# A decoder layer's opening with the shift as a bias, late modulation work deferred, and ten unread products

### What is the reference?

```python
SEQ, D_MODEL = 2048, 1024        # per core
def reference(x, c, ...):
    sc = silu(c)
    mod = sc @ ada_w + ada_b                         # 6 vectors of 1024
    shift_m, scale_m, gate_m, shift_f, scale_f, gate_f = split(mod, 6)
    h = x * (1.0 + scale_m) + shift_m
    z = h @ w_in                                     # 7 groups of 512 columns
    cg, xin, bg, q, k, v, g = z
    y_conv = bg * short_conv(cg * xin, conv_w)       # causal, 3 taps
    r = groupnorm(retention(rotary(q), rotary(k), v))  # 4 heads, chunks of 128
    mix = concat([y_conv, silu(g) * r]) @ w_out
    x = layernorm(ALPHA * x + gate_m * mix)
    h = x * (1.0 + scale_f) + shift_f
    ff = (silu(h @ w_gate) * (h @ w_up)) @ w_down    # 2816 wide
    return layernorm(ALPHA * x + gate_f * ff)
```

### Which lines change?

The first token block's c1 is computed from x times scale alone, held in the second modulation buffer (`hT[1]`). The shift's part of it is computed as 64 products with one column each (the shift split into two bf16 parts), and is added as a bias when ScalarE evacuates c1. The first `w_in` block is loaded ahead of the two shift blocks of the modulation weights, and in one piece. Ten products of 512 columns, whose result nothing reads, stand between the bias products and the second part of the convolution. The third late modulation product moves from iteration 3 to iteration 4, the later ones are spread up to iteration 8 and so are their loads; the modulation of the third x block, convolution parts of later blocks, and loads of a gate row and of a rotary table move to later iterations. At the end GpSimd's additions for rows 13 and 14 change places with the roots of rows 14 and 15.

```diff
 # fillers()
-    for n in (2, 3):
-        c = conv(4 + n)
-        F[n] = [[c[0]] + x(2, 4 * n - 8, 4 * n - 7), ada(n - 1) + x(2, 4 * n - 7, 4 * n - 5), [c[1]] + x(2, 4 * n - 5, 4 * n - 4), [c[2]]]
-    c = conv(8) + conv(9) + conv(10) + conv(11)
-    F[4] = [[c[0]], [], [c[1]] + ada(3), []]
-    F[5] = [[c[2]], [], [c[3]] + ada(4), [c[4]]]
-    F[6] = [[c[5]], [], [c[6]] + ada(5), []]
-    F[7] = [[c[7]], [], [c[8]] + ada(6), [c[9]]]
-    F[8] = [[c[10]] + x(3, 0, 2), x(3, 2, 4), [c[11]] + ada(7), [("c1", 12)]]
-    F[8][2] = [c[11]] + x(3, 4, 8) + ada(7)
+    c = conv(6)
+    F[2] = [[c[0]], ada(1), [c[1]], [c[2]]]
+    c = conv(7)
+    F[3] = [[c[0]] + x(2, 0, 1), x(2, 1, 2), [c[1]] + x(2, 2, 4), [c[2]]]
+    F[4] = [ada(2) + x(2, 4, 6), x(2, 6, 8), [("c1", 8)], []]
+    F[5] = [[("c2", 8)], [], [("c3", 8)] + ada(3), [("c1", 9)]]
+    F[6] = [[("c2", 9)], [], [("c3", 9)] + ada(4), []]
+    F[7] = [[("c1", 10)], [], [("c2", 10)] + ada(5), [("c3", 10)]]
+    F[8] = [[("c1", 11)] + x(3, 0, 2), ada(6) + x(3, 2, 4), [("c2", 11)] + x(3, 4, 8) + ada(7), [("c3", 11), ("c1", 12)]]
...
 # TensorE, the opening
-            for i in range(4):
+            for i in range(3):
                 e.wait_ge(d_ada[2 + i], 16)
                 mod_columns(adab[i], (4, 4, 5, 6)[i], (0, 4, 0, 0)[i])
-            for half in range(2):
-                e.wait_ge((d_win[0], s["d_win0b"])[half], 16)
-                e.wait_ge(s["act_h"], 2 * half + 2)
-                e.wait_ge(s["dve_h"], 2 * half + 2)
-                for cc in range(4):
-                    for kc in range(4 * half, 4 * half + 4):
-                        ins = e.matmul(ps[cc], lhsT=win[:, 0, kc, cc * 128:(cc + 1) * 128], rhs=hT[0][:, kc, :],
-                                       start=(kc == 0), stop=(kc == 7))
-                    if half == 1:
-                        ins.then_inc(s["pe_c1"], 1)
+            e.wait_ge(d_win[0], 16)
+            e.wait_ge(s["act_hu"], 4)
+            e.wait_ge(s["dve_hu"], 4)
+            for cc in range(4):
+                for kc in range(8):
+                    ins = e.matmul(ps[cc], lhsT=win[:, 0, kc, cc * 128:(cc + 1) * 128], rhs=hT[1][:, kc, :],
+                                   start=(kc == 0), stop=(kc == 7))
+                ins.then_inc(s["pe_c1"], 1)
+            e.wait_ge(d_ada[5], 16)
+            mod_columns(adab[3], 6, 0)
+            e.wait_ge(s["dve_sh"], 2)
+            for cc in range(4):
+                for kc in range(8):
+                    for part in range(2):
+                        ins = e.matmul(ps[7][:, cc:cc + 1], lhsT=win[:, 0, kc, cc * 128:(cc + 1) * 128], rhs=sh2[:, kc, part:part + 1],
+                                       start=(kc == 0 and part == 0), stop=(kc == 7 and part == 1))
+            ins.then_inc(s["pe_b1"], 1)
+
+            for _ in range(10):
+                e.matmul(ps[4], lhsT=win[:, 0, 0, 0:128], rhs=win[:, 0, 1, :], start=True, stop=True)
+            e.wait_ge(s["act_h"], 4)
+            e.wait_ge(s["dve_h"], 4)
+            e.wait_ge(s["dve_b1"], 1)
             e.wait_ge(d_win[1], 16)
             for cc in range(4):
                 proj_conv(1, cc, 4 + cc).then_inc(s["pe_c2"], 1)
...
 # ScalarE
+            e.wait_ge(s["dve_mod"], 1)
+            e.wait_ge(d_x[0], 16)
+            for dc in range(4):
+                e.activation(out=hT[1][:, dc, :], in_=xblk[:, dc, :], func=AF.Copy, scale=modT[:, 8 + dc:9 + dc]).then_inc(s["act_hu"], 1)
             for dc in (0, 1, 4, 5):
                 e.wait_ge(s["dve_mod"], 2 if dc < 4 else 3)
                 h_mod(0, dc)
+            e.wait_ge(s["dve_b1"], 1)
             for cc in range(4):
                 e.wait_ge(s["pe_c1"], cc + 1)
-                e.activation(out=Cs4[cc], in_=ps[cc], func=AF.Copy).then_inc(s["act_cs"], 1)
+                e.activation(out=Cs4[cc], in_=ps[cc], func=AF.Identity, bias=b1[:, cc:cc + 1], scale=one1[:, 0:1]).then_inc(s["act_cs"], 1)
...
 # VectorE
+            for dc in range(4, 8):
+                e.tensor_scalar(out=hT[1][:, dc, :], in0=xblk[:, dc, :], scalar1=modT[:, 8 + dc:9 + dc], scalar2=None,
+                                op0=ALU.mult).then_inc(s["dve_hu"], 1)
...
+                if half == 1:
+                    e.tensor_scalar(out=sh2[:, :, 0], in0=modT[:, 0:8], scalar1=1.0, scalar2=None, op0=ALU.mult).then_inc(s["dve_sh"], 1)
+                    e.wait_ge(s["dve_sh"], 1)
+                    e.tensor_tensor(out=sh2[:, :, 1], in0=modT[:, 0:8], in1=sh2[:, :, 0], op=ALU.subtract).then_inc(s["dve_sh"], 1)
                 h_mod(0, 4 * half + 2)
                 h_mod(0, 4 * half + 3)
+            e.wait_ge(s["pe_b1"], 1)
+            e.tensor_scalar(out=b1, in0=ps[7][:, 0:4], scalar1=1.0, scalar2=None, op0=ALU.mult).then_inc(s["dve_b1"], 1)
...
 # GpSimd: order of the first loads, the late modulation loads, the end
             x_load(0)
+            win_load(0)
             for i in range(2, 4):
                 ada_load(adab[i], d_ada[2 + i], ADA_FIRST[i])
-            e.dma_start(out=win[:, 0, 0:4, :], in_=win_d[:, 0, 0:4, :]).then_inc(d_win[0], 16)
-            e.dma_start(out=win[:, 0, 4:8, :], in_=win_d[:, 0, 4:8, :]).then_inc(s["d_win0b"], 16)
             for j in range(1, 4):
                 win_load(j)
...
-                if n < 7:
-                    e.wait_ge(s["pe_ada"], 4 + n)
-                    ada_load(adal[(n + 1) % 2], d_ada[(n + 1) % 2], ADA_LATER[n + 1])
+                if n in (1, 2, 4, 5, 6, 7):
+                    j = n + 1 if n < 3 else n
+                    e.wait_ge(s["pe_ada"], 4 + j - 1)
+                    ada_load(adal[j % 2], d_ada[j % 2], ADA_LATER[j])
...
-                    if n == NT - 1:
+                    if n == NT - 2:
                         affine_x2(n - 1)
                     rstd_row(n, l2[n % 2], s["dve_mv2"], s["pl_ve2"], s["pl_rstd2"], s["act_x2"])
-                    if 1 <= n < NT - 1:
+                    if 1 <= n and n != NT - 2:
                         affine_x2(n - 1)
...
 # SyncE
-            e.wait_ge(d_win[0], 16)
+            e.wait_ge(d_win[1], 16)
             e.dma_start(out=identb, in_=identb_d).then_inc(s["d_idb"], 16)
...
-            e.dma_start(out=G_f, in_=adabg_d[1:2, :].partition_broadcast(128)[:, 0, :]).then_inc(s["d_gate1"], 16)
-            e.wait_ge(s["dve_rb"], 8)
-            e.dma_start(out=rope[0].rearrange("p a b -> p (a b)"), in_=rope_d[2]).then_inc(d_rope[0], 16)
             for n in range(3, NT):
...
+                if n == 6:
+                    e.dma_start(out=G_f, in_=adabg_d[1:2, :].partition_broadcast(128)[:, 0, :]).then_inc(s["d_gate1"], 16)
+                    e.wait_ge(s["dve_rb"], 8)
+                    e.dma_start(out=rope[0].rearrange("p a b -> p (a b)"), in_=rope_d[2]).then_inc(d_rope[0], 16)
```

More of the change, by code:

```diff
@@ L100, in filler_banks @@
     B = {("c1", 4): 0}
-    B.update({("ada", j): j + 1 for j in range(3)})
+    B.update({("ada", j): j + 1 for j in range(2)})
     B.update({("h2", g): (2, 3, 2, 3, 0, 1, 2, 3)[g] for g in range(8)})
@@ L228, in build @@
     eps1 = A.alloc([1], F32)
+    one1 = A.alloc([1], F32)
     modT = A.alloc([32], F32)
     mod2 = A.alloc([16], F32)
+    sh2 = A.alloc([8, 2], BF16)
+    b1 = A.alloc([4], F32)
     G_m = A.alloc([D], F32)
@@ L304, in build @@
         "d_xt0 d_xt1 d_wgu0 d_wgu1 d_wgu2 d_wgu3 d_wgu4 d_wgu5 d_wgu6 d_out0 d_out1 d_out2 d_out3 d_wd0 d_wd1 "
[1 row of a table removed]
-        "pe_ada pe_qk pe_vg pe_c1 pe_c2 pe_c3 pe_trqk pe_S pe_r pe_T pe_try pe_out pe_h2 pe_gu pe_dn "
-        "act_sc act_h act_v act_sg act_yT act_cs act_qkT act_u16 act_rn act_x1 act_h2 act_si act_x2 "
-        "dve_z dve_mod dve_h dve_ada dve_m2 dve_rb dve_u dve_pm dve_yv dve_yc dve_bn dve_mv dve_u32a "
[1 row of a table added]
+        "pe_ada pe_b1 pe_qk pe_vg pe_c1 pe_c2 pe_c3 pe_trqk pe_S pe_r pe_T pe_try pe_out pe_h2 pe_gu pe_dn "
+        "act_sc act_hu act_h act_v act_sg act_yT act_cs act_qkT act_u16 act_rn act_x1 act_h2 act_si act_x2 "
+        "dve_z dve_mod dve_hu dve_sh dve_b1 dve_h dve_ada dve_m2 dve_rb dve_u dve_pm dve_yv dve_yc dve_bn dve_mv dve_u32a "
         "dve_res dve_bn1 dve_mv1 dve_nmr1 dve_lng dve_lnb dve_a dve_dn dve_bn2 dve_mv2 dve_lng2 dve_last "
@@ L458, in fill @@
                     e.wait_ge(s["dve_rb"], 4)
-                if it in (("ada", 0), ("ada", 1), ("ada", 2)):
+                if it in (("ada", 0), ("ada", 1)):
                     e.wait_ge(s["act_sg"], it[1] + 2)
@@ L592, in _ @@
                         e.wait_ge(s["act_sg"], 4)
-                        e.wait_ge(s["dve_ada"], 3)
+                        e.wait_ge(s["dve_ada"], 2)
                     proj_tok(n, 0, s["pe_qk"])
@@ L859, in _ @@
             e.memset(U32, 0.0)
+            e.memset(one1, 1.0)
             e.memset(zero2, 0.0).then_inc(s["dve_z"], 1)
@@ L871, in h_mod @@
                 e.wait_ge(d_x[0], 16 * (tb + 1))
+                if tb == 1 and dc == 4:
+                    e.wait_ge(s["pe_c1"], 4)
```

### What does the profiler show before the change?

One profiled execution on the slowest core, in us unless ns is written; L12 is line 12 of the kernel. 1 busy time (PEld: TensorE's weight loads), 2 busy tenths in 40 slices (PEclk: granted clock), 3 DMA queues, 4 the chain that ended last, 5 costly groups with the idle time before them and its releaser, 6 DMA issues.

```text
span 830.3 us, 12685 instructions; the slowest of 8 cores (826.0 to 830.3 us)
## 1 busy us (share of the span) xinstructions
PE 767.1 (92%) x4232; PEld 380.1 (46%) x4232; DVE 438.6 (53%) x745; ACT 222.9 (27%) x392; POOL 275.3 (33%) x302
## 2 busy tenths in 40 slices
PE   0098989999999999999999999999999999999993
PEld 0033445544554555545544444444444444444661
DVE  0137354675787765475489833212124422278866
ACT  1111353436334465514431100111110011122321
POOL 2012244755655543111044300121210024344755
PEclk9999998999999999999999999999999999999997
DMA  8999989550202552355366500242421026434212
GB/s 149 197 177 217 175 243 197 122 137 5 76 21 77 137 119 77 82 120 124 57 144 154 134 1 0 77 99 54 99 55 25 1 77 151 78 77 127 93 74 113
DMA packets 19934, 85.96 MB, mean 104 GB/s; under 512 B 2464, under 2 KB 2720, under 8 KB 17056
## 3 DMA queue, kind: packets, MB, share of 16 engines
q0 software_dynamic: 8496, 43.52, 29.9%
q1 hardware_dynamic: 11376, 41.64, 14.7%
HBM read 116.08 MB, written 8.39 MB: 150 GB/s over the span
## 4 chain that ended last, share of the span: by engine, by line
PE 82%; DMA 9%; issue 3%; DVE 2%; POOL 2%; ACT 1%; DVEq 0%; POOLq 0%; ACTq 0%
PE ps L624 37%; PE ps L651 18%; PE ps L382 8%; PE ps L438 6%; PE ps L373 6%; DMA arena<-ada_w_l 6%; DMA arena<-x_l 4%; PE ps L390 2%; PE ps L445 2%; PE ps L507 1%; PE ps L481 1%; POOL arena L1238 1%; PE ps L547 0%; PE ps L549 0%; PE ps L533 0%
## 5 line engine op out<-in xcount | busy, mean ns | idle before, releaser
L624 PE MATMUL ps<-arena 128*128 128x512 bf16 (+1 forms) x1520 | 308.7, 363 | 0.0
L624 PEld LDWEIGHTS ps<-arena 128*128 128x128 bf16 x1520 | 148.6, 98 | 155.7 <-issue 1.7
L651 PE MATMUL ps<-arena 128*128 128x512 bf16 x704 | 154.6, 379 | 0.9 <-DVE arena L1066 0.9
L1066 DVE TENSOR_TENSOR arena<-ps,arena 128x512 bf16<-128x512 f32 (+1 forms) x95 | 61.8, 651 | 165.0 <-PE ps L624 149.8
L813 ACT ACTIVATE arena<-ps 128x512 f32<-128x512 f32 (+1 forms) x95 | 53.3, 564 | 308.3 <-PE ps L624 308.2
L651 PEld LDWEIGHTS ps<-arena 128*128 128x128 bf16 x704 | 68.8, 98 | 82.7 <-issue 1.2
L382 PE MATMUL ps<-arena 128*128 128x512 bf16 x384 | 86.8, 379 | 0.1
L373 PE MATMUL ps<-arena 128*128 128x512 bf16 x352 | 83.5, 386 | 3.2 <-ACT arena L705 2.3
L1328 POOL TENSOR_TENSOR arena<-arena 128x1024 bf16<-128x1024 f32 x22 | 52.5, 2388 | 102.1 <-PE ps L651 101.6
L1264 POOL DMA_DIRECT2D arena<-w_gu_l x37 | 21.6, 586 | 170.3 <-PE ps L624 165.0
L1112 DVE TENSOR_TENSOR arena<-ps,arena 128x512 f32<-128x512 f32 x62 | 42.2, 689 | 36.1 <-PE ps L651 35.9
(11 more groups left out here) (92 smaller groups left out, 737.4 us busy)
## 6 DMA issues: line engine op xcount, KB each, us to landing
arena<-w_gu_l POOLq DMA_DIRECT2D x37, 512.0 KB, 5.4
arena<-ada_w_l POOLq DMA_DIRECT2D x12, 1024.0 KB, 11.7
arena<-w_down SPq DMA_DIRECT2D x22, 512.0 KB, 3.7
arena<-x SPq DMA_DIRECT2D x16, 512.0 KB, 3.7
out<-arena SPq DMA_DIRECT2D x15, 512.0 KB, 2.7
arena<-w_in_l POOLq DMA_DIRECT2D x6, 1024.0 KB, 46.9
arena<-x_l POOLq DMA_DIRECT2D x2, 2048.0 KB, 26.2
arena<-x_l SPq DMA_DIRECT2D x2, 2048.0 KB, 17.0
```

Of the source, the lines that this page charges most:

```text
L624: ins = e.matmul(ps[pb + gu][:, 0:ncol], lhsT=wgu[w][:, gu, kc, :], rhs=h2T[b][:, kc, cs], start=(kc == 0), stop=(kc == 7))
L651: ins = e.matmul(ps[pb + half], lhsT=aT[:, tb, fi, t * 128:(t + 1) * 128], rhs=wd_s[:, fi, half * 512:(half + 1) * 512], start=(fi == 0), ...
L1066: e.tensor_tensor(out=aT[:, b, fi, cs], in0=ps[2 * (k % 2) + 1][:, 0:ncol], in1=sgate[k % 4][:, 0:ncol], op=ALU.mult).then_inc(s["dve_a"], 1)
```

### What were the times without the change?

| what | value |
|---|---|
| median of 3 runs | 830.68 us (830.34 to 884.51) |
| the profiled execution's own time | 831.83 us |
| span of the slowest core (core 1) | 830.3 us |
| spans of the eight cores | 826.0 to 830.3 us |
| mean granted TensorE clock, by core | 0.990 to 0.994 |
| TensorE busy | 767.1 us, 92% of the span |
| VectorE, ScalarE, GpSimd busy | 53%, 27%, 33% |
| chain that ended last, by engine | TensorE 82%, DMA 9%, issue 3%, VectorE 2%, GpSimd 2%, ScalarE 1% |

### Did it help?

Change in run time: +0.43%.

| what | before | after |
|---|---|---|
| median time | 830.68 us | 834.04 us (833.30 to 834.65, 5 runs) |
| ratio after to before | | 1.0043, 95% interval 1.0030 to 1.0056 |
| the profiled execution's own time | 831.83 us | 834.04 us |
| span of the slowest core | 830.3 us (core 1) | 832.5 us (core 5) |
| spans of the eight cores | 826.0 to 830.3 us | 827.6 to 832.5 us |

The change made the kernel slower by 0.43%, where 827 us, 3.7 us faster, was forecast; the time lies outside the forecast's range. Some executions of these kernels ran with a lower granted clock on one die (the 884.51 us in the range of the kernel before is over 6% above its others); ratios are of the other executions.

A forecast was written before the change was run, and what follows sets the result against it. The prediction took the kernel as TensorE-bound almost throughout, with the software DMA queue deciding before about 75 us; opening +1.0, retention -4.5 and tail -0.5 gave about 827 us, range 823.5 to 831.5.

The forecast's parts named there:

- plus 1.0 forecast: Opening: second convolution part starts near 55.2 us, not 51.50; three blocks then run unwaited to about 76.2, before 75.24; cost about 1 us.
- the prediction's strongest objection: Opening: one-column products between 49.4 and 53 us halve the clock, slowing what follows; the gap staying fast held barely likelier than not.
- minus 4.5 forecast: Retention iterations 2 to 8: 2.88 us DMA wait, about 2.2 of half clock and 0.5 of slow small products go; gain about 4.5.
- the retention wait only moves: Retention iterations: the wait moves instead of going; with the halved clock in the opening it gives 832 us.
- its way to a slower result: Opening and retention: clock halves behind the one-column products and the retention wait only moves, for 832 us; slower given chance 0.02.
- minus 0.5 forecast: Tail: reordered GpSimd additions (4.64 us) let the last row's root come earlier, row 14's store later; gain 0.5 us at most.

### Why was the prediction wrong?

**The main cause.** The kernel took 834.04 us instead of 830.68 for two reasons of about the same size, each shown by its part of the change alone, built on the kernel before (830.07 us beside these runs). The new order of GpSimd's additions and roots at the end alone took 832.28 us (ratio 1.0025): it makes an addition of GpSimd's overlap a VectorE instruction, which then takes 2.85 us instead of 1.30. The deferrals in the retention iterations alone took 831.93 us (1.0022): they take one DMA wait away and let more waiting come elsewhere, 7.75 us instead of 6.0 over iterations 1 to 10 (mean over the cores). The new opening, with the shift as a bias and the ten unread products, took 830.31 us alone (0.9998). The three ratios multiply to 1.0045; measured for the whole was 1.0043.

**The opening: plus 1.0 forecast, nothing measured on the slowest core.** The prediction let the second convolution part start later and had most of that absorbed by waits further on. This step held: the second part starts at 53.8 instead of 51.3 us (mean over the cores), TensorE's waits between it and the k projection shrank from 2.25 to 0.47 us, and the k projection's start moved by 0.3 us. The clock did fall behind the one-column products, as the prediction's strongest objection had it, on three of the eight cores of the changed kernel (granted 0.50). On these three no wait is left in front of the k projection, which starts there at 81.6 us and on the other five at 80.1, so there the fall was not hidden. But the kernel before had lost the full clock in the same stretch on three cores too, behind its wait for the second x block. The ten products have an effect: without them the opening alone lost the full clock on eight cores instead of three. But 829.87 us without them and 830.31 us with them are no difference that the intervals can tell.

The slowest core's time hides something here: with the new opening alone the mean span over the eight cores and the runs fell from 827.0 to 825.8 us. Why the slowest core did not gain with the others is not shown.

**The retention iterations: minus 4.5 forecast, plus 1.8 measured.** The prediction took off a 2.88 us DMA wait in front of the third late modulation product and the half clock behind it, left about 1 us of waiting for GpSimd's gating in its place, and added nothing else. Three steps of that term failed.

First, the 2.88 us DMA wait was read from the slowest core as if every core had it. In the trace of the kernel before it was 0 on one core, 1.1 and 1.2 on two, and 2.6 to 3.4 on five; the mean is 2.1. What the deferrals add instead, they add on all eight.

Second, the half clock was tied to that DMA wait. In the kernel before it did come behind it: on the five cores with the long wait it took 3.41 us each, on the core without one nothing. But other gaps bring it too. With the DMA wait gone, TensorE waited 1.2 to 1.3 us for GpSimd's gating at the same place, and 0.5 and 1.0 us for ScalarE in the next iteration, where before it had waited 0.7. On five of the eight cores of the changed kernel the granted clock fell behind one of these places, and on the slowest behind both (0.53 to 0.62), where it took 3.42 us in all, as much as on the slowest core before. Averaged over the cores, and over three profiles of the retention part as it was, the time lost to it (one minus the granted clock, times the length) went from 1.85 to 1.30 us only.

Third, and this turned the sign, the prediction summed what went and did not ask what the moved work had been covering. The late modulation product now stands in iteration 4 where a whole convolution part stood (0.94 us of TensorE work instead of 1.7), and two of ScalarE's modulations are queued behind it; waits in that iteration, for ScalarE and at its end for GpSimd's rotary additions, went from 1.3 to 2.7 us. Further back three convolution parts of one group meet in iteration 8, and the next group waits for VectorE's output of them: waits in iterations 8 and 9 went from 0.2 to 1.8. Over iterations 1 to 10, with equal work, the waits rose from 6.0 to 7.75 us and the length from 141.8 to 143.4. No single placing can be blamed: with the convolution parts one place earlier, waits in iterations 8 and 9 fell to 0.3 and those in 5 to 7 rose to 3.0, and the time stayed at 832.86 us. How the loss divides between the moves is not settled. The prediction had named "the retention wait only moves" as a part of its way to a slower result, but gave it no price of its own.

**The tail: wrong sign, minus 0.5 forecast, plus 1.7 measured.** Each of the last rows (tiles of 128 tokens) is centred by VectorE, gets a root of its variance and an added bias from GpSimd, and is stored. The prediction saw that row 14's store would come later, but not that row 13's addition, put ahead of row 14's root, would now run while VectorE centres row 14. Both the addition and the centring read two operands in SBUF. The centring took 2.8 to 2.9 us instead of 1.30 on every core of the changed kernel, and the GpSimd instruction that came next took 1.17 us instead of 0.19. With only row 14's addition moved, the centring kept 1.29 us and the stretch from the last down-projection block to the end was 18.5 us; with both moved it was 20.0, and before 18.3. So the overlap costs 1.5 us and the rest 0.24. The slowest cores' timelines agree: from the centring's start to the end of row 14's addition, behind which the last stores go, it takes 7.41 us with row 14's addition moved alone and 8.96 with both moved, and the 1.55 us between them are the centring's own. VectorE's additions that take one operand from PSUM kept their 1.28 us for two while GpSimd was adding, in the kernel before. The Trainium skill says this on the page "SBUF — State Buffer", under "Who interferes with whom": a VectorE instruction with two SBUF inputs contends with a GpSimd instruction that reads SBUF, the ports that they share are an exclusive lock, and "Issue order, not op shape, decides who blocks." The trace agrees: GpSimd's addition began first and ended at 820.25, the centring ended at 821.34, about 1.1 us later, and GpSimd's next instruction ended at 821.39.

**The size of the whole.** With the measured terms, 0 for the opening, 1.8 for the retention iterations and 1.7 for the tail, in place of 1.0, minus 4.5 and minus 0.5, the sum from 830.7 is 834.2; measured was 834.04. That is closer than the parts are known: each ratio's interval reaches some 0.7 us to either side.

### What carries over to other kernels?

When work is moved out of a gap, price the gap without it: take what the next releaser in the chain (here GpSimd's gating and ScalarE's head norm) would end instead, on every core, not only on the slowest. Look at moved instructions of GpSimd and VectorE as a pair, and keep a two-operand SBUF instruction of the one from starting within one of the other. A filler that keeps TensorE's clock up pays only where no wait behind it takes up what it gives; here, with and without ten of them, the time was the same. And read what a part of a change does on the mean of the cores beside the slowest one: the two need not move together.

### What did the runs show of the hardware that had not been expected?

- Behind the first convolution part TensorE did only one-column products with short waits between them. The granted clock then fell to 0.50 on all eight cores when the second part came next, and on three of the eight when ten wide products stood between.
- In the opening the first products run slow while the granted clock reads 1.00: 32 products took 8.5 to 10 us after a start with only one-column products, and 7.07 later. About the first ten of them start 427 ns apart, the others 216 ns.
- A rotary table of 384 KB, issued by SyncE while the DMA engines were busy all the time (share 0.85 to 1.12), landed after 19.3 us on the slowest core; put behind the second `w_in` block it let VectorE wait 1.57 us for it on the slowest core.
- With the new opening the stretch from the first gate/up product to the last down-projection block was 485.7 us on every core instead of 486.4. The cause stays open.
